# Projection weights loaded by converting DMAs, the norm's weight on the activations, and first attention loads placed earlier

### What does this kernel compute?

```python
hn = _rmsnorm(x, mix_norm_w)                 # x: (8, 4096, 1024)
proj = hn @ w_in                             # w_in: (1024, 4096)
aq, ak, av, ag, hq, hf, hi, hg = jnp.split(proj, 8, axis=-1)   # 512 columns each
aq = _partial_rotary(aq, positions); ak = _partial_rotary(ak, positions)
attn = _longnet_mixture(aq, ak, av)          # windows (128,1), (512,4), (2048,16)
lb = lower_bounds
f = lb + (1.0 - lb) * jax.nn.sigmoid(hf)
rec = _hgrn2_chunked(silu(hq), 1.0 - f, hi, jnp.log(f))
y_attn = _head_rmsnorm(attn, attn_out_norm_w, 8) * jax.nn.silu(ag)
y_hgrn = _head_rmsnorm(rec, hgrn_out_norm_w, 4) * jax.nn.silu(hg)
x = x + jnp.concatenate([y_attn, y_hgrn], -1) @ w_out
return _rmsnorm(x, final_norm_w)
```

### What was edited?

The weights of each kind are loaded by two DMAs of GpSimd that read float32 and write bfloat16 straight into the weight tile. The staging tiles, the conversions on three engines and their semaphores are gone. The norm's weight, broadcast over the partitions in a new input `mnw`, multiplies the activations in the norm itself. GpSimd scales the states in the first stage too. The loads of the first head pair are issued by ScalarE in the last projection stage and wait for the first four stages' outputs only, and the tiles of attention are laid out anew so that they fit beside what that stage still uses. TensorE, VectorE and GpSimd enter attention on narrower waits; ScalarE and VectorE meet the old full wait just before their first norm.

```diff
+        mnw = sb("mnw_sb", [128, D], F32)
-        wst = [sb(f"wst{i}", [128, 2, 512], F32) for i in range(3)]
...
 def sp_p(e):
-            for n in range(16):
-                weights(n)
+            e.dma_start(out=mnw[:], in_=mnw_d).then_inc(s_mnw, 16)
...
                 if st == NST - 1:
-                    for b in range(2):
-                        e.wait_ge(s_vo[b], 32 * NST)
-                    e.wait_ge(s_pj, gidx(st, "ak", 3) + 1)
-                    load_v4(e, 0)
-                    load_v1(e, 0)
-                    load_v16(e, 0)
                     rotated_out(st)
                     for c in H4:
                         recurrence_out(c)
-                    gate_out(0)
-                    e.wait_ge(s_roo, 32 * NST)
-                    load_kq(e, 0)
-                    for c in range(1, 4):
+                    for c in H4:
                         gate_out(c)
...
 def proj(st, k, u, evicted):
                 if st == 0:
-                    n = 4 * KINDS.index(k) + 4
-                    e.wait_ge(s_WD, n)
-                    second_half(e, n)
+                    e.wait_ge(s_W[k], 32)
...
 def act_p(e):
+            def first_keys_queries():
+                for b in range(2):
+                    e.wait_ge(s_qo[b], 16 * NST)
+                    e.wait_ge(s_ko[b], 16 * NST)
+                    e.wait_ge(s_vo[b], 16 * NST)
+                e.wait_ge(s_roo, 16 * NST)
+                e.wait_ge(s_pj, gidx(NST - 1, "V", 3) + 1)
+                load_kq(e, 0)
+                load_v4(e, 0)
+
+            def first_values():
+                e.wait_ge(s_pj, gidx(NST - 1, "ak", 3) + 1)
+                e.dma_start(out=AM[:], in_=cst_d[:, C_AMASK:C_AMASK + 256]).then_inc(s_AM, 16)
+                load_v16(e, 0)
+                load_v1(e, 0)
...
                 queries_a(st, 0)
+                if not more:
+                    first_keys_queries()
                 decays(st, 1)
...
                 keys_a(st, 3)
-                if st == 0:
-                    state_b(st, 2)
+                if not more:
+                    first_values()
                 norm(st, 0)
...
 def x_norm(st, j):
-                e.tensor_scalar(out=hn[n % 2][:], in0=xt[j][:], scalar1=rstd[:, j:j + 1], scalar2=None, op0=ALU.mult).then_inc(s_hn, 1)
+                e.scalar_tensor_tensor(out=hn[n % 2][:], in0=xt[j][:], scalar=rstd[:, j:j + 1], in1=mnw[:], op0=ALU.mult, op1=ALU.mult).then_inc(s_hn, 1)
...
 def pool_p(e):
+            for k in KINDS:
+                for m in range(2):
+                    e.dma_start(out=W[k][:, 4 * m:4 * m + 4, :], in_=win_v[:, 4 * m:4 * m + 4, WCOL[k]:WCOL[k] + 512]).then_inc(s_W[k], 16)
             for n, (t, val) in enumerate(((stC, 0.0), (attm[0], 0.0), (attm[1], 0.0), (vst[0], 1.0), (vst[1], 1.0))):
...
 def pe_b(e):
-            stage_wait(e, 1, "pe")
+            e.wait_ge(s_sgA, 4 * NST)
+            e.wait_ge(s_LNR, 4 * NST)
+            e.wait_ge(s_U, 16 * NST)
+            e.wait_ge(s_Y1, 4 * NST)
```

More of the change, by code:

```diff
@@ L71, in build @@
     cst_d = nc.dram_tensor("cst", [128, NCST], F32, kind="ExternalInput").ap()
+    mnw_d = nc.dram_tensor("mnw", [128, D], F32, kind="ExternalInput").ap()
     fnw_d = nc.dram_tensor("fnw", [128, D], F32, kind="ExternalInput").ap()
@@ L116, in build @@
         hn = [sb(f"hn{i}", [128, 1024], BF16) for i in range(2)]
-        NW = 5
-        wst = [sb(f"wst{i}", [128, 2, 512], F32) for i in range(3)]
+        mnw = sb("mnw_sb", [128, D], F32)
         RST = sb("RST", [128, 512], F32)
@@ L160, in build @@
         COS, SIN, ra, rb = CS[:, 0, :], CS[:, 1, :], rab[:, 0, :], rab[:, 1, :]
-        wst += [CS, rab]
         RO1 = sb("RO1", [128, 512], BF16)
@@ L179, in build, with stretch_tiles @@
         kTb, qTb, V4, V1 = [None] * 2, [None] * 2, [None] * 2, [None] * 2
-        V16 = None
-        for i in range(2):
+        def stretch_tiles(i):
             kTb[i] = sb(f"kTb{i}", [128, S], BF16)
@@ L185, in build @@
             V1[i] = sb(f"V1_{i}", [128, 17, 192], BF16)
[L186 to L189, removed]
+        stretch_tiles(0)
+        V16 = sb("V16", [128, 16, 2, 192], BF16)
+        AM = sb("AM", [128, 256], F32)
+        mska = [sb(f"mska{b}", [128, 2, 4, 128], BF16) for b in range(2)]
+        scx = sb("scx", [128, 2], F32)
         Pa = [sb(f"Pa{i}", [128, 2, 512], BF16) for i in range(5)]
@@ L194, in build @@
         P1 = [sb(f"P1_{i}", [128, 2, 512], BF16) for i in range(6)]
-        mska = [sb(f"mska{b}", [128, 2, 4, 128], BF16) for b in range(2)]
-        AM = sb("AM", [128, 256], F32)
-        scx = sb("scx", [128, 2], F32)
+        accF = [sb(f"accF{i}", [128, 2, 512], F32) for i in range(2)]
+        acc = sb("acc16", [128, 2, S // 2], F32)
+        stretch_tiles(1)
         SQX = sb("SQX", [128, 512], BF16)
@@ L240, in build @@
         s_end = {k: sem("end_" + k) for k in ("pe", "act", "dve", "pool")}
[L241 to L244, removed]
+        s_mnw = sem("mnw")
+        s_W = {k: sem("W_" + k) for k in KINDS}
         s_xt = [sem(f"xt{j}") for j in H4]
@@ L349, in bank_of @@
             return pp[gidx(st, k, u) % 3]
[L351 to L359, removed]
         def sp_p(e):
@@ L380, in sp_p @@
                 e.dma_start(out=cs_d[k].rearrange("f (g i) -> g f i", g=16), in_=t).then_inc(s_cso, 16)
-            for n in range(16, 20):
-                weights(n)
             def load_tables(st):
@@ L388, in load_tables @@
                     e.wait_ge(s_cso, 32)
-                    e.wait_ge(s_WD, 32)
-                    second_half(e, 32)
                 for k, t in enumerate((COS, SIN)):
@@ L398, in rotated_out @@
                     e.dma_start(out=rot_v[:, 8 * k:8 * k + 8, tsl], in_=t[:]).then_inc(s_roo, 16)
-            def arriving(n, st):
-                if st == 0:
-                    weights(n)
             for st in range(NST):
@@ L411, in sp_p @@
                     e.dma_start(out=qk_d[c][:, tsl], in_=qst[c % 2][:]).then_inc(s_qo[c % 2], 16)
-                    arriving(20 + c, st)
                 if st == 0:
@@ L419, in sp_p @@
                     e.dma_start(out=qk_d[4 + c][:, tsl], in_=kst[c % 2][:]).then_inc(s_ko[c % 2], 16)
-                    arriving(24 + c, st)
                 for b in range(2):
@@ L431, in sp_p @@
                     e.dma_start(out=v_d[n * 128:(n + 1) * 128, :], in_=vst[j % 2][:].rearrange("p c e -> p (c e)")).then_inc(s_vo[j % 2], 16)
-                    arriving(28 + j, st)
                 def x_rows(j):
@@ L666, in gate_a @@
                 e.activation(out=sgA[n % 3][:], in_=t, func=AF.Silu).then_inc(s_sgA, 1)
[L668 to L683, removed]
             def keys_a(st, c):
@@ L763, in act_p @@
                 x_evict(0, j)
-                weights(j)
-            for n in range(4, 8):
-                weights(n)
             e.wait_ge(s_tab, 9)
@@ L775, in act_p @@
                     query(st, h)
-                    if st == 0:
-                        weights(8 + h)
                 log_f(st, 0)
@@ L791, in act_p @@
                 keys_t(st, 1)
-                if st == 0:
-                    state_b(st, 0)
                 queries_a(st, 3)
@@ L797, in act_p @@
                 keys_t(st, 2)
-                if st == 0:
-                    state_b(st, 1)
                 keys_a(st, 1)
@@ L811, in act_p @@
                 norm(st, 1)
-                if st == 0:
-                    state_b(st, 3)
                 if more:
@@ L975, in dve_p @@
             e.tensor_copy(out=trib[:], in_=tp[6][:, 128:256]).then_inc(s_con, 1)
+            e.wait_ge(s_mnw, 16)
             for j in H4:
                 x_norm(0, j)
-            for n in range(8):
-                weights(n)
             tables()
@@ L984, in dve_p @@
                 more = st + 1 < NST
[L986 to L989, removed]
                 if more and st:
@@ L993, in dve_p @@
                         x_square(st + 1, j)
-                arriving(8, 12)
                 values(st, 0)
@@ L997, in dve_p @@
                 sums_of_log(st, 0)
-                arriving(12, 13)
                 values(st, 2)
                 sums_of_log(st, 1)
-                arriving(13, 14)
                 values(st, 3)
                 products(st, 0)
-                arriving(14, 16)
                 sums_of_log(st, 2)
                 products(st, 1)
-                arriving(16, 18)
                 masked(st, 0)
@@ L1010, in dve_p @@
                 products(st, 2)
-                arriving(18, 20)
                 states(st, 0)
@@ L1014, in dve_p @@
                 products(st, 3)
-                arriving(20, 22)
                 states(st, 1)
                 masked(st, 2)
-                arriving(22, 24)
                 states(st, 2)
                 scale(st, 0)
-                arriving(24, 26)
                 masked(st, 3)
                 states(st, 3)
-                arriving(26, 28)
                 if st == 0:
@@ L1028, in dve_p @@
                 scale(st, 1)
```

(23 more changed lines are left out.)

### What did one profiled run look like?

The page is one execution under the profiler, slowest core; times in us unless marked ns, Lnnn a source line. Parts: engine busy times, 40 slices in busy tenths (PEclk is TensorE's granted clock), DMA queues, the critical chain, the costliest instruction groups (busy, mean ns, idle before and its releaser), DMA issues.

```text
span 1074.8 us, 20608 instructions; the slowest of 8 cores (1054.5 to 1074.8 us)
## 1 busy us (share of the span) xinstructions
PE 898.9 (84%) x5792; PEld 480.6 (45%) x5792; DVE 592.1 (55%) x920; ACT 633.4 (59%) x1020; POOL 428.6 (40%) x506
## 2 busy tenths in 40 slices
PE   1757799989989899898998657877788888789987
PEld 1323334445444454444544334544556656534333
DVE  4274546464474644645517146568467567656666
ACT  3534546556465564665646457777687877833434
POOL 1155535525455254551535435564452643600000
PEclk9987898999999999999999969778898988989999
DMA  8748532423315133152221584466575370069897
GB/s 236 205 132 229 170 75 78 142 45 111 91 66 141 46 115 88 65 139 45 70 60 56 149 173 120 131 162 151 126 213 136 76 201 16 13 243 296 282 313 280
DMA packets 126765, 147.44 MB, mean 137 GB/s; under 512 B 67392, under 2 KB 100800, under 8 KB 126144
## 3 DMA queue, kind: packets, MB, share of 16 engines
q1 hardware_dynamic: 126656, 146.13, 47.8%
HBM read 103.89 MB, written 42.21 MB: 136 GB/s over the span
## 4 chain that ended last, share of the span: by engine, by line
PE 50%; DVE 14%; DMA 12%; issue 10%; ACT 9%; SPq 3%; DVEq 1%; POOL 1%; ACTq 0%; POOLq 0%
PE pp L497 21%; PE pp L495 7%; PE pO L1392 6%; PE psc L1373 5%; ACT P L1421 4%; DVE CUM L901 3%; PE pc L1598 3%; PE pc L1600 3%; DMA yhl<-yh_scr 2%; DVE acc L1478 2%; DVE Mt L909 2%; DMA zt<-x 2%; DMA wst<-w_in 2%; DVE kinv L924 1%; PE ptr L506 1%
## 5 line engine op out<-in xcount | busy, mean ns | idle before, releaser
L1373 PE MATMUL psc<-qTb,kTb 64*128 64x128 bf16 (+1 forms) x936 | 110.9, 361 | 35.1 <-DMA qTb<-qk_scr 15.3
L1421 ACT ACTIVATE P<-psc 128x1024 bf16<-128x1024 f32 (+2 forms) x128 | 115.1, 952 | 22.3 <-PE psc L1373 22.1
L1544 POOL TENSOR_SCALAR_AFFINE_SELECT P<-P 128x512 bf16<-128x512 bf16 x128 | 90.6, 711 | 86.2 <-ACT P L1421 86.1
L1392 PE MATMUL pO<-P,V 128*128 128x128 bf16 (+1 forms) x752 | 102.3, 317 | 0.1
L1067 POOL TENSOR_TENSOR qdec<-QS,E 128x512 bf16<-128x512 f32 x32 | 47.9, 1498 | 129.5 <-ACT E L725 113.0
L1392 PEld LDWEIGHTS pO<-P,V 128*128 128x128 bf16 x752 | 82.7, 132 | 20.0 <-issue 17.1
L1373 PEld LDWEIGHTS psc<-qTb,kTb 64*128 64x128 bf16 x936 | 52.1, 124 | 82.5 <-issue 70.9
L893 DVE CAST Vt<-pp 128x512 bf16<-128x512 f32 x32 | 22.0, 687 | 108.8 <-PE pp L495 108.8
L1598 PE MATMUL pc<-WO,yT 128*128 128x512 bf16 x256 | 67.4, 387 | 12.2 <-DMA yhl<-yh_scr 12.1
L1059 POOL TENSOR_SCALAR stB<-stS,gt 128x128 bf16<-128x128 f32 x84 | 49.5, 605 | 64.9 <-DVE stS L955 64.6
L1546 POOL TENSOR_SCALAR_AFFINE_SELECT P<-P 128x512 bf16<-128x512 bf16 x112 | 74.1, 662 | 0.0
(11 more groups left out here) (172 smaller groups left out, 1834.5 us busy)
## 6 DMA issues: line engine op xcount, KB each, us to landing
xt<-x SPq DMA_DIRECT2D x32, 512.0 KB, 5.6
zt<-x SPq DMA_DIRECT2D x32, 512.0 KB, 8.7
out<-zt SPq DMA_DIRECT2D x32, 512.0 KB, 5.9
V<-v_scr SPq DMA_DIRECT2D x16, 768.0 KB, 8.5
wst<-w_in SPq DMA_DIRECT2D x20, 512.0 KB, 5.5
v_scr<-vst SPq DMA_DIRECT2D x32, 192.0 KB, 2.3
qk_scr<-qst SPq DMA_DIRECT2D x32, 128.0 KB, 2.0
qk_scr<-kst SPq DMA_DIRECT2D x32, 128.0 KB, 2.0
```

The costliest lines, as they stand in the source:

```text
L1373: ins = e.matmul(out=t[:, hh, col:col + w], lhsT=kTb[s % 2][hp, ks], rhs=qTb[s % 2][hp, qs], start=True, stop=True)
L1392: ins = e.matmul(out=pO[G % 2][:, hh, oc], lhsT=vb[:, hh * 64:hh * 64 + 128], rhs=prob(gp)[:, hh, col:col + w], start=g in opens and n_ == ...
L1421: e.activation(out=cols_of(prob(g)[:], g), in_=cols_of(psc[ring_of_unit[g] % 2][:], g), func=AF.Exp, scale=0.125).then_inc(s_exp, 1)
L1544: ins = e.affine_select(out=same, in_=same, pattern=[[0, 2], [0, 2], [1, 128]], compare_op=ALU.is_ge, fill=0.0, base=0, channel_multiplier=-1)
```

### How fast was the old version?

| | |
|---|---|
| time, median of 3 runs | 1068.29 us (1063.68 to 1070.5) |
| profiled execution | 1076.36 us |
| its span, slowest core | 1074.8 us (cores 1054.5 to 1074.8) |
| PE busy | 898.9 us (84%) |
| ACT busy | 633.4 us (59%) |
| DVE busy | 592.1 us (55%) |
| POOL busy | 428.6 us (40%) |
| DMA moved | 147.44 MB, mean 137 GB/s |

### What was predicted before the run?

It took TensorE to bound the projection stages, with the first stage lengthened by waits for weights. 1068.3 - 32 (first stage) - 12 (attention gap) + 4 (ScalarE issues) + 2 (norm) = 1030 us, between 1010 and 1062 in 8 cases of 10.

### What happened to the run time?

The kernel now needs 0.88% less time.

| | before | after |
|---|---|---|
| time, median of 9 runs | 1070.5 us | 1061.33 us |
| ratio, 95% interval | | 0.9912 (0.9888 to 0.9937) |
| span of the profiled execution, slowest core | 1074.8 us | 1057.5 us |
| spans of the 8 cores | 1054.5 to 1074.8 us | 1044.6 to 1057.5 us |

The change makes the kernel about 9 us faster; 38 us were forecast.

What follows compares the result with a forecast made beforehand.

Steps and rivals of the forecast that it cites:

- first stage: First projection stage: without conversions and waits for weight pieces it ends near 106 us instead of 138.2, 32 us earlier.
- gap before attention: Start of attention: queries loaded during the last projection stage are there in time, saving 12 of TensorE's 15 us wait.
- issues on ScalarE: Attention loads issued from ScalarE's queue: the 4.1 us issue of strided values and smaller ones delay evictions, 4 us lost.
- norm: Norm's multiplication on VectorE: grows from 0.9 to about 1.6 us, 32 times, mostly in idle time; 2 us on the path.
- the stage can end near 34 + 67.3, with 5 us of leftover waits: First projection stage: first projection at 34 us plus a 67.3 us stage gives 101 us, 106 with leftover waits.
- the starting point: End of the first projection stage before the change, taken as 138.2 us, from which the 32 us gain was counted.
- the first projection: Start of the first stage: estimated at 34 us instead of 27, because x now shares the queues with the weights.
- the length of a steady stage: Projection stages after the first: seven stages bound by TensorE, taken as 67.3 us each.
- The rate of the weight stream: Loads at the start: at 249 GB/s, 16.8 MB of weights, 2.1 MB of x and 0.5 MB of norm weight take 78 us.
- The feared case: Converting DMAs at about 130 GB/s or GpSimd's first work held back: 1074 us or more; slower by over 1% given 0.09.
- the attention part: Start of attention: 12 us of TensorE's wait saved, 4 us lost to issues on ScalarE; 8 us net.

### Why was the prediction wrong?

It forecast 1030 us, between 1010 and 1062, as 1068.3 - 32 (first stage) - 12 (gap before attention) + 4 (issues on ScalarE) + 2 (norm). Measured in its session were 1070.5 us before and 1061.3 us after, ratio 0.9912 (0.9888 to 0.9937). The direction was right and the time still lies at the upper edge of the range, but the gain was forecast four times too large, and most of that is the first stage's term.

**The main cause: two stops of TensorE in the first stage that are no waits for weights were left standing.** ScalarE waits 10.3 us until a store of keys has landed that SyncE issued behind 2 MB of x, and 6.2 us for VectorE's late squares of the next x; TensorE stood 13.1 us for these after the change, 14.2 us before it. Moving the x loads ahead took 7.1 us off the begin of the second stage, moving the squares too 13.5 us (123.7 to 110.2 us), and the last output matmul started at 1028.0 us instead of 1043.4. The prediction had put the whole excess of the first stage down to waits for weights. That excess was 37.6 us over a steady stage (105.4 - 67.8, mean of the cores). On the core that was read 20.5 us were waits for weights, which all went, and 14.2 us were these two stops. The stage became 18.6 us shorter, but its first projection starts 10.1 us later, since x and the norm weight now share the DMA engines with the weights; that leaves 8.5 us.

**First stage: 32 us forecast, 8.5 us measured.** The step that failed is "the stage can end near 34 + 67.3, with 5 us of leftover waits". But for rounding, its 23.5 us of error are:
- 14.1 us leftover waits: 19.1 (123.7 - 36.9 - 67.7) instead of 5. With both stops moved 5.4 us were left.
- 6.0 us the starting point: the second stage was read as beginning at 138.2 us, from a line of the chain inside it; on that core, the slowest, it began at 134.2 us, and the mean of the cores is 132.2.
- 2.9 us the first projection, at 36.9 us instead of 34. Holding the weight loads back until x and the norm weight had landed moved it to 29.9 us and gained nothing at the second stage (124.5 us), since TensorE then waited 6.3 us for F and 3.5 us for Q. So this piece of the sum is real in the count, but that order did not win it.
- 0.4 us the length of a steady stage: 67.7 us instead of 67.3.

**The rate of the weight stream: right.** 78 us were estimated for weights, x and norm weight at 249 GB/s; on core 0 the last weights landed 83 us into the span, 33 us ahead of their use, and TensorE waited for no weight. Issuing all of them took GpSimd 12 us (1.56 to 13.5 us), and its memsets were done at 16.7 us, 20 us ahead of the first projection. The feared case, a stream of about 130 GB/s or GpSimd's first work held back, did not come.

**Gap before attention: right.** 12 us forecast; between the last ag projection and the first scores 13.5 us passed before and 2.3 us after.

**Issues on ScalarE: right mechanism, too small.** 4 us forecast. The last projection stage lost 6.4 us against before (its last F to its last ag projection: 53.9 to 60.3 us), and with the first attention loads back on SyncE and the full waits between the parts this stretch took 53.7 us. With this the attention part nets 4 to 6 us, where 8 were forecast: without it the last output matmul starts at 1047.7 us, against 1043.4 and 1041.7 in two executions of the change.

**Norm on VectorE: right that it hides, nothing instead of 2 us.** The instruction grew from 893 to 1522 ns, a mean over 32, and a steady stage kept its length (67.8 us before, 67.7 after).

### What carries over to other kernels?

A stage that is 38 us longer than its like has a list of waits, not one: add up what TensorE waited for in it by releaser before crediting the whole excess to the cause that the change removes. A release that ends in another engine (here ScalarE's squares) is to be followed to what that engine waited for, and a store that frees a small buffer is better issued ahead of large loads (with the loads moved the next stage began 7.1 us earlier). Transfers issued from an engine that evicts PSUM cost it their issue time; for one load of values with a strided source that was 3.45 us.

### What did the runs show of the hardware?

Converting DMAs are counted by what they write. The profile gives the weights' queue 8.39 MB, where the float32 source is 16.8 MB. The bytes read from HBM, 103.89 MB before and 104.42 after, differ by 0.53 MB, the size of the norm weight, so the source is read in full. So 155 GB/s at a DMA share of 1.12 in the window of 50 to 60 us is not a slow stream: in the first 85 us core 0 moved these 16.8 MB and 6.28 MB on the queue of SyncE, 271 GB/s counted by the source, against 249 GB/s for plain loads in the first 20 us of the kernel before. The Trainium skill, "DMA: Bandwidth & Descriptors", section "SWDGE vs HWDGE vs iDMA", has conversion in a DMA for GpSimd's descriptor path alone; here GpSimd needed 12 us for 16 DMAs of 512 source rows of 2 KB each, 0.75 us per DMA.

A stop of TensorE costs more than its length: behind the stop of 7.3 us on core 0 the granted clock was 0.50 (the 1.2 GHz level) between 85 and 90 us and 0.70 in the next 5 us. On core 2 the eight matmuls behind its stop of 9.0 us took 3.62 us, where the eight at 94.74 us took 1.73 us.
